# Zero products in four waits, a last norm fused with its gain and stored tile by tile, and another order in the last dilated pair and of ScalarE's activation in the experts

**Profile.** How to read it: one execution, slowest core, us unless ns; L and a number is a source line. 1 busy time by engine, 2 the same in 40 slices (tenths; PEclk the granted TensorE clock), 3 DMA queues, 4 the chain that set the end, 5 groups by cost and what they waited for, 6 DMA issues and landing times.

```text
span 2075.8 us, 34398 instructions
## 1 busy us (share of the span) xinstructions
PE 1985.0 (96%) x14276; PEld 1691.1 (81%) x14276; DVE 1396.4 (67%) x1945; ACT 997.6 (48%) x1142; POOL 21.3 (1%) x36
## 2 busy tenths in 40 slices
PE   8999998999999999999999989999999999889997
PEld 7999986777886777788899776888888899677886
DVE  4555546788787668766765666777777755747776
ACT  3544445566665657644452424444544532415443
POOL 1000000000000000000000000000000000000000
PEclk9999999999999999999999999999999999999999
DMA  7545523788322679645544112555455543104552
GB/s 261 170 151 175 201 73 142 256 311 334 134 102 90 244 265 356 260 156 193 196 184 163 41 64 90 186 192 194 164 194 193 198 168 112 62 3 162 186 195 95
DMA packets 42055, 358.85 MB, mean 173 GB/s; under 512 B 4815, under 2 KB 4959, under 8 KB 8144
## 3 DMA queue, kind: packets, MB, share of 16 engines
q1 hardware_dynamic: 38704, 341.93, 44.4%
q0 software_dynamic: 3232, 15.19, 2.3%
HBM read 355.98 MB, written 1.12 MB: 172 GB/s over the span
## 4 chain that ended last, share of the span: by engine, by line
PE 78%; DVE 8%; DMA 5%; ACT 5%; DVEq 2%; issue 1%; SPq 0%; ACTq 0%
PE psum L903 15%; PE psum L480 14%; PE psum L481 13%; PE psum L482 13%; PE psum L905 7%; DMA ring<-moe_w 5%; PE psum L2824 2%; DVE ring_lo L494 1%; ACT ring_hi L1138 1%; PE psum L837 1%; PE psum L1717 1%; PE psum L1745 1%; PE psum L2953 1%; ACT ring_hi L1169 1%; DVE ring_lo L1143 1%
## 5 line engine op out<-in xcount | busy, mean ns | idle before, releaser
L903 PE MATMUL psum<-xT_both,ring_hi 128*128 128x512 f32 x1344 | 478.5, 399 | 2.5 <-DVE xT_both L680 1.3
L494 DVE TENSOR_TENSOR ring_lo<-ring,ring_hi 128x3072 fp32r<-128x3072 f32 (+1 forms) x120 | 398.5, 3320 | 92.7 <-ACT ring_hi L488 92.5
L905 PE MATMUL psum<-xT_both,ring_lo 128*128 128x256 f32 x1344 | 377.1, 281 | 0.0
L488 ACT CAST ring_hi<-ring 128x3072 fp32r<-128x3072 f32 (+1 forms) x120 | 327.2, 2730 | 90.1 <-DMA ring<-mix_w 78.6
L903 PEld LDWEIGHTS psum<-xT_both,ring_hi 128*128 128x128 f32 x1344 | 252.5, 188 | 65.5 <-issue 3.3
L482 PE MATMUL psum<-xT_both,ring_lo 128*128 128x256 f32 x960 | 272.3, 284 | 0.0
L905 PEld LDWEIGHTS psum<-xT_both,ring_lo 128*128 128x128 f32 x1344 | 253.8, 189 | 2.8
L1143 DVE TENSOR_TENSOR ring_lo<-ring,ring_hi 128x2048 fp32r<-128x2048 f32 x86 | 196.3, 2286 | 31.0 <-ACT ring_hi L1138 30.5
L957 ACT COPY scratch<-psum 128x512 f32<-128x512 f32 x84 | 49.4, 588 | 292.7 <-PE psum L905 292.5
L482 PEld LDWEIGHTS psum<-xT_both,ring_lo 128*128 128x128 f32 x960 | 184.8, 193 | 0.0
L1138 ACT CAST ring_hi<-ring 128x2048 fp32r<-128x2048 f32 x86 | 164.7, 1915 | 39.9 <-DMA ring<-moe_w 39.9
(11 more groups left out here) (470 smaller groups left out, 3710.2 us busy)
## 6 DMA issues: line engine op xcount, KB each, us to landing
ring<-ff_w SPq DMA_DIRECT2D x88, 1536.0 KB, 6.5
ring<-moe_w SPq DMA_DIRECT2D x94, 1024.0 KB, 6.7
ring<-mix_w SPq DMA_DIRECT2D x20, 1536.0 KB, 6.5
ring<-dil_qk SPq DMA_DIRECT2D x23, 1024.0 KB, 4.8
ring<-proj_w SPq DMA_DIRECT2D x16, 1024.0 KB, 4.8
ring<-dil_v SPq DMA_DIRECT2D x8, 1536.0 KB, 6.5
ring<-sb_w SPq DMA_DIRECT2D x8, 1536.0 KB, 8.2
scratch<-rel_dram POOLq DMA_DIRECT2D x16, 384.0 KB, 4.3
```

What stands on the lines that cost most here:

```text
L488: nc.scalar.copy(ring_hi[:, s, 0:floats], ring[:, s, 0:floats]).then_inc(high_ready, 1)
L494: nc.vector.tensor_tensor(ring_lo[:, s, 0:floats], ring[:, s, 0:floats], ring_hi[:, s, 0:floats].bitcast(F32), ALU.subtract).then_inc(low_ ...
L903: nc.tensor.matmul(psum[:, bank, :].rearrange("p (w n) -> p w n", w=2), ring_hi[:, s, cols], xT_both[:, :, k, :], start=(k == 0), stop=False)
L905: last = nc.tensor.matmul(psum[:, bank, 0:SEQ], ring_lo[:, s, cols], xT_hi[:, k, :], start=False, stop=(k == KC - 1))
```

**Old kernel.**

- time, median of 3 runs: 2072.31 us (2068.88 to 2073.53)
- the profiled execution: 2077.47 us, span 2075.8 us
- TensorE, matmul: 1985.0 us busy, 96% of the span
- VectorE: 1396.4 us, 67%
- ScalarE: 997.6 us, 48%
- DMA: 358.85 MB, 173 GB/s in the mean
- chain that ended last: TensorE 78%, VectorE 8%, DMA 5%, ScalarE 5%

**Task.**

```python
def moe_ffn(x, router_w, router_b, w_gate, w_up, w_down):
    scores = jax.nn.sigmoid(xt @ router_w)              # best group of 4, then its best 2 experts
    ...
    def expert_block(args):
        xi, e = args
        return (jax.nn.silu(xi @ w_gate[e]) * (xi @ w_up[e])) @ w_down[e]

def second_block(x, ...):
    for l in range(DEPTH):
        x = x + 0.5 * swiglu(rmsnorm(x, ffn1_norm[l]), ffn1_w_gate[l], ffn1_w_up[l], ffn1_w_down[l])
        h = rmsnorm(x, mix_norm[l])
        u = h @ w_in[l]
        ...
        y_mla = mla_mixer(ml_qa, ml_kva, positions, ...)
        x = x + jnp.concatenate([y_conv, y_rwkv, y_ret, y_mla], axis=-1) @ w_out[l]
        x = x + 0.5 * swiglu(rmsnorm(x, ffn2_norm[l]), ffn2_w_gate[l], ffn2_w_up[l], ffn2_w_down[l])
    return rmsnorm(x, final_norm)
```

**Change tried.** Zero products are added in front of the first transposes (14, before the rows are there), behind the bias products of the dilated attention (6), behind the router's picks (8) and in front of the transposes of the latent attention's probabilities (8). The last norm multiplies row scale and gain in one instruction for each tile, and each tile is stored by a DMA of its own. In the last dilated pair ScalarE copies the third probabilities before it casts a unit of the output projection, VectorE copies the attention's output before it splits that unit, and TensorE weighs the last values before the third unit's products, which now stand later. In the experts ScalarE's silu stands ahead of one cast in the small steps and in the single-part steps.

```diff
--- before.py
+++ after.py
@@ -681,6 +681,24 @@
                                                           in1=hi, op0=ALU.mult, op1=ALU.subtract)
                     last.then_inc(turned_used, 1)
 
+        def dve_last_norm(update):
+
+            u, v = dve_u, nc.vector
+            for t in range(TILES):
+                v.wait_ge(acc_ready, u.ready + TILES * (t + 1))
+                v.scalar_tensor_tensor(out=x[:, t, :], in0=acc[:, t, :], scalar=update, in1=x[:, t, :],
+                                       op0=ALU.mult, op1=ALU.add).then_inc(acc_used, 1)
+            u.acc += 1
+            u.ready += 2 * TILES
+            v.wait_ge(rowv_full, 16 * 5)
+            for t in range(TILES):
+                u.dev += 1
+                v.wait_ge(dev_ready, u.dev)
+                v.reciprocal(lead[:, t, 3:4], lead[:, t, 2:3])
+                v.drain()
+                v.scalar_tensor_tensor(out=hn[:, t, :], in0=x[:, t, :], scalar=lead[:, t, 3:4], in1=rowv[:, 0, :],
+                                       op0=ALU.mult, op1=ALU.mult).then_inc(final_ready, 1)
+
         def act_norm(ln=False, rms=False, gain=None, turn=True, flip=False, between=None):
 
             u = act_u
@@ -1225,6 +1243,7 @@
                                          rows[:, t, k * P:(k + 1) * P], spread_s[:, t, 0:SEQ],
                                          start=(t == 0), stop=(t == TILES - 1))
                 last.then_inc(picked, 1)
+            pe_warm(8, 6)
 
         def act_router(l):
             act = nc.scalar
@@ -1520,12 +1539,13 @@
                     high(i - 1)
                     ex_act_later_half(l, e + 1, 0); ex_act_later_half(l, e + 1, 1)
                     fold(i)
+                    silu(i)
                     split(e + 1, 1)
-                    silu(i)
                 else:
                     high(i - 1)
-                    split(e + 1, 0); split(e + 1, 1)
+                    split(e + 1, 0)
                     silu(i)
+                    split(e + 1, 1)
                     split(e, 2)
                 take_y(i - 1)
             high(N_STEPS - 1)
@@ -1671,6 +1691,7 @@
                 last = nc.tensor.matmul(psum[0:HEADS, 4 + g, 0:3 * P], rel_tab[0:BUCKETS + 1, :],
                                         hot[0:BUCKETS + 1, g * 3 * P:(g + 1) * 3 * P], start=True, stop=True)
             last.then_inc(rel_ready, 1)
+            pe_warm(6, 7)
 
         def pe_dilated():
             pe = nc.tensor
@@ -1784,11 +1805,12 @@
             turn_probs(p, 2, par, True)
             weigh(p, 1, par)
             turn_probs(p, 3, par, True)
-            pe_out_products(slots, 0, 2)
             weigh(p, 0, par)
             pe.wait_ge(o_copied, PAIRS)
-            for u in range(3):
-                pe_out_products(slots, 1, u)
+            pe_out_products(slots, 1, 0)
+            pe_out_products(slots, 1, 1)
+            pe_out_products(slots, 0, 2)
+            pe_out_products(slots, 1, 2)
             pe_out_products(slots, 0, 3)
             pe_out_products(slots, 1, 3)
             pe_u.o += 4
@@ -1865,13 +1887,13 @@
                 elif more:
                     dve_out_unit(0)
                     dve_out_unit(1)
-                else:
-                    dve_out_unit(2)
-                    dve_output(2)
                 v.wait_ge(o_ready, p + 1)
                 dst = oT[:, bass.ds(p, 1), :].rearrange("p o (t n) -> p (o t) n", t=TILES)
                 v.tensor_copy(dst, psum[:, 7, 0:SEQ].rearrange("p (t n) -> p t n", t=TILES)[:, :, ::-1])\
                  .then_inc(o_copied, 1)
+                if not more:
+                    dve_out_unit(2)
+                    dve_output(2)
 
             split(0, DIL_V)
             v.wait_ge(rel_ready, 1)
@@ -1929,11 +1951,11 @@
                 exps(p, 0, par); exps(p, 1, par); more and split(p + 1, 1); qk(0)
                 end = not more
                 take_probs(p, 0, par, end); exps(p, 2, par); exps(p, 3, par); take_probs(p, 1, par, end)
+                more and split(p + 1, 2)
+                take_probs(p, 2, par, end); more2 and split(p + 2, 0)
                 if end:
                     act_out_unit(2)
                     act_output(2, o_copied, PAIRS - 2)
-                more and split(p + 1, 2)
-                take_probs(p, 2, par, end); more2 and split(p + 2, 0)
                 if more and not more2:
                     act_out_unit(0)
                 qk(1)
@@ -2659,6 +2681,7 @@
                                  small[:, W_VB:W_VB + SEQ], start=True, stop=True)
             last.then_inc(ml_made, 1)
             pe.wait_ge(rt_done, l + 1)
+            pe_warm(8, 0)
             pe.wait_ge(ml_copied, 3 * l + 3)
             for h in range(MIX_HEADS):
                 pe.wait_ge(ml_probs, MIX_HEADS * l + h + 1)
@@ -3151,9 +3174,10 @@
                 load_units(sp, d["mix_w"][l], U_CHUNKS // 3, UNIT)
                 load_units(sp, d["proj_w"][2 + l], 4, 2 * D)
                 load_units(sp, d["ff_w"][2 * l + 1], FF_CHUNKS, UNIT)
-            sp.wait_ge(final_ready, 1)
-            sp.dma_start(out[0].rearrange("(t p) n -> p t n", p=P), hn).then_inc(stored, 16)
-            sp.wait_ge(stored, 16)
+            for t in range(TILES):
+                sp.wait_ge(final_ready, t + 1)
+                sp.dma_start(out[0][t * P:(t + 1) * P, :], hn[:, t, :]).then_inc(stored, 16)
+            sp.wait_ge(stored, 16 * TILES)
 
         def pool_second_block():
             pool = nc.gpsimd
@@ -3198,11 +3222,7 @@
                 if l < DEPTH - 1:
                     dve_raw_norm(0.5, col(l + 1, V_F1, KC))
                     dve_split(1)
-            dve_norm(0.5, rms=True, turn=False, halves=2)
-            nc.vector.wait_ge(rowv_full, 16 * 5)
-            for t in range(TILES):
-                last = nc.vector.tensor_tensor(hn[:, t, :], hn[:, t, :], rowv[:, 0, :], ALU.mult)
-            last.then_inc(final_ready, 1)
+            dve_last_norm(0.5)
 
         def act_second_block():
             for l in range(DEPTH):
@@ -3259,6 +3279,8 @@
 
         @block.tensor
         def _(pe):
+            pe.wait_ge(zero_ready, 1)
+            pe_warm(14, 0)
             pe.wait_ge(x_loaded, 16)
             pe.wait_ge(ident_loaded, 16)
             pe_turn(x, counted=False)
```

**Estimate beforehand.** TensorE, busy 96% of the span, was taken as the bound, so only its waits and lower clock give time back. 6 + 2.5 + 1.5 + 2 = 12 us, less about 1, gave 11 us: 2061 us, range 2053 to 2069.

**Effect.** Run time went down by 0.59%.

| | before | after |
|---|---|---|
| time, median | 2072.31 us (2068.88 to 2073.53, 5 runs) | 2060.1 us (2057.97 to 2062.54, 5 runs) |
| ratio to before | | 0.9941, 95% interval 0.9926 to 0.9955 |
| span of the profiled execution | 2075.8 us | 2056.6 us |
| TensorE, matmul | 1985.0 us, 96% | 1985.7 us, 97% |

The change takes 12.2 us of 2072. The two profiled executions differ by more, 19.2 us: the one of before lay 5 us above its median. So single stretches are read over all the traces of this case, and sums from the medians.

A forecast was written before the change was run, and what follows sets the result against it.

The forecast's parts named there:

- Silu: In the experts' small steps: silu ahead of the next expert's cast removes the wait of about 1.0 us; 6 us gained.
- the 3.1 us before the other hidden rows: In the experts: this wait stays mostly, as weights arrive late there and the wait moves to the split.
- Last norm: At the kernel's end: one multiplication for each tile and the first half stored early; 2.5 us less.
- Last dilated pair: The 2.2 us wait for copied probabilities goes, a wait for the next copy opens; 1.5 us less.
- Zero products: Before the latent attention's transposes they fill a wait: 1 us per layer, 2 in all; overrunning a wait loses about 1.
- The way to slower that was named: Late casts stall VectorE's splits 1 us in 16 single-part steps, start's lower clock loses 3 us: 19 us lost; slower 0.05.

**Why the forecast of 2061 us held, and which of its terms did not.**

The change took 12.2 us, 2072.31 to 2060.1 us. The main cause is the new place of ScalarE's silu in the experts: with it alone put back, the kernel took 2066.11 us, 6.0 us more by the medians and 7.2 us by the ratios to the kernel before. The second is the last norm, 3.4 us by the trace. A kernel with these two parts alone took 2061.56 us, 8.7 us less than the kernel before beside it (2070.28 us); without the norm's 3.4 us that leaves 5.3 us for the silu. The sum of the forecast, 11 us, came out. Three of its terms did not, and that their errors offset each other is luck: the norm gave more, the pair's order less, and the zero products nothing in the whole.

- **Silu, forecast 6 us: the mechanism and the size were right.** ScalarE had cast 128x2048 elements in 1.90 us ahead of a 0.41 us silu whose input was ready, and TensorE stood still about 1.0 us in each of eight small steps. With silu first these 8.1 us are gone. So are the 3.1 us before the other hidden rows, which the forecast expected to move to the weights' splits: where only the silu and the norm were changed, TensorE's waits for the low parts of weights at the experts rose from 7.1 to 10.7 us, by 3.6 us. 11.2 less 3.6 is 7.6 us; the experts' stretches shrank by 8.5 us in that trace, with the clock up in both kernels.
- **Last norm, forecast 2.5 us, measured 3.4 us: the mechanism was right, the size short.** From TensorE's last product to the end it is 7.6 us in place of 11.0, the same within 0.1 us in every trace with the new norm. 2.0 us are VectorE's, where the forecast took 1.7 us. The other 1.4 us are the store's, where it took 0.8 us: 4.4 us passed from VectorE's end to the span's with one store of 1 MB, and 3.0 us with the second half as a store of its own. The Trainium skill (DMA: Bandwidth & Descriptors, section "Anatomy of one DMA — SWDGE (gpsimd) path") puts a transfer that GpSimd issues at about 2.0 us and 1 us more for each 436 KB; an estimate worked out from that is 4.4 us for 1 MB and 3.2 us for 512 KB. Here SyncE issues the stores, and the trace's 4.4 us agrees, while its 3.0 us lies 0.2 us below.
- **Last dilated pair, forecast 1.5 us: this step failed as reasoned.** The forecast let a wait of 2.2 us go for a new one of about 0.7 us. The new order has two waits for the same copies, 0.98 and 0.60 us, so that only 0.6 us of waiting went. What else the first two traces show there is the clock. In the kernel before, the granted clock fell behind the wait (0.65 of full speed in the 4 us from 294 us), and the 24 products there took 2.83 us, against 1.53 us after. With the old order put back into the whole change the wait of 2.2 us returned and the clock stayed at 1.00: from the third unit's transposes to the end of the output products it took 22.9 us, against 22.4 us with the new order. In the kernel before, and with the silu and the norm alone, where the clock fell behind the wait, it took 24.5 us. So the order alone is worth 0.5 us, and with the clock 2.1 us.
- **Zero products, forecast 2 us gained in the latent attention and 1 us lost: both terms too small, and in the whole they cancel.** In the latent attention they save 1.5 us a layer, 3.0 in all: eight zero products of 1.89 us in all leave 0.60 us of a wait of 2.38 us, and the 16 transposes behind take 1.97 us instead of 3.50 in the first layer. What they save is the clock. It fell there in five of six layers without them and in none of eight with them; in the one layer without them where it stayed up, the transposes took 1.94 us. But without all four groups the kernel took 2058.4 us, a ratio of 0.9942 against 0.9941 with them. Three places can take the 3 us back, and how much each takes is not settled. Early in the experts the granted clock fell to 0.66 over 5 us with the zeros and stayed at 1.00 without those behind the router; it fell there in four of six layers with them and in one of eight without. The two experts' stretches were 3.5 us shorter without them, but such a stretch differs by up to 2.5 us even between traces with the same instructions and the clock up. At the start, the forecast saw that TensorE would only reach V's weights sooner, and the trace shows the 2.7 us wait; in three of the four traces with zeros at the start the clock then fell behind it. In the recurrence behind the latent attention the clock fell in five of eight layers with these zeros (83.1 to 84.5 us instead of 82.0) and in two of six without.
- **The way to slower that was named: half of it came.** It let the start fall back to the lower clock behind the wait for V. That happened in three of four traces and cost 1.2 to 2.0 us (the last bias load of the pair loop was issued at 227.9 to 228.4 us, against 226.4 to 226.7 us in the other traces). Its other half, splits delayed by 1 us in each single-part step, did not come: TensorE's waits for the low parts of expert weights rose by 4.4 us at most in all, from 7.1 to 11.5 us, in the kernel without the zero products behind the router.

The start's clock is shown below in two stretches, first of the kernel with the silu's old place and then of the whole change (length, busy time and instructions of each engine, granted clock, DMA share, GB/s). The programs of the two kernels are the same up to there:

```profile
20.00:24.00 4.00, 2.49 (x9) 2.50 (x10) 4.00 (x3) 2.31 (x3) 1.00 (x2) 0.75 0.58 233
24.00:28.00 4.00, 3.50 (x17) 3.18 (x15) 1.37 (x2) 0.00 (x0) 2.53 (x5) 0.82 0.94 330
```

```profile
20.00:24.00 4.00, 2.46 (x14) 2.46 (x15) 4.00 (x3) 2.24 (x3) 0.96 (x2) 1.00 0.77 262
24.00:28.00 4.00, 3.35 (x20) 3.03 (x19) 2.93 (x3) 0.00 (x0) 2.53 (x5) 1.00 0.91 312
```

The first gives 0.75 and 0.82 of full speed in the column before the last two, the second 1.00 twice.

What stays open: whether the pair's order and the zero products bring anything beyond the silu and the norm. The whole change has a ratio of 0.9941 (0.9926 to 0.9955), the two parts alone 0.9961 (0.9946 to 0.9975).

**What to carry to other kernels.**

In an engine's fixed order, put the short instruction that another engine waits for ahead of the long one that only fills a buffer, and then look at what now waits for the filling. At the end of a kernel, one fused instruction for each tile saved 2.0 us on VectorE, and storing the first half while the second is computed saved 1.4 us more. Zero products that fill a wait can keep TensorE's clock up behind it, but judge them by the whole time and more than one trace: here one group saved 1.5 us in each layer where the clock would else have fallen, and four groups together saved nothing that could be measured.

**What the runs showed of the hardware.**

TensorE's granted clock fell to its lower level, 1.2 GHz, at different places in traces of the same instructions. A recurrence took 82.0 us where the clock stayed up, 83.1 to 84.5 us with one stretch of low clock, and 84.9 us in both layers of the kernel before, each with one such stretch. The time of a run goes with this clock. Of the 21 runs of the kernel before, which spread over 11.7 us, the nine with a mean granted clock of 0.995 or more took 2065.3 to 2070.7 us, and the five with 0.991 or 0.992 took 2071.2 to 2075.9 us.

The Trainium skill (TensorE: Matmul & The Clock Gate, section "Part 1: The HAM clock gate (the "warmup" mystery)") says that the count of slow matmuls at a kernel's start varies from run to run with the same kernel. The traces agree: the first 22 products of the first projection took 0.40 us or more each in the kernel before, and only the first 12 in the kernel with the silu and the norm alone, whose program is the same up to there.

The like shows in the middle of a kernel, in the 1.94 and 2.79 us of the same 16 transposes behind the same wait of 2.38 us. So a stretch of low clock in one trace is no fixed cost of the wait ahead of it.
